# Index heads summed by ScalarE and GpSimd, selected heads normalised on ScalarE, first attention scores ahead of the recurrence's output

**Trace summary.** The page is one execution under the profiler, slowest core; times in us unless marked ns, Lnnn a source line. Parts: engine busy times, 40 slices in busy tenths (PEclk is TensorE's granted clock), DMA queues, the critical chain, the costliest instruction groups (busy, mean ns, idle before and its releaser), DMA issues.

```text
span 1516.6 us, 20230 instructions
## 1 busy us (share of the span) xinstructions
PE 1451.4 (96%) x7601; PEld 1179.8 (78%) x7601; DVE 621.9 (41%) x1156; ACT 586.9 (39%) x1135; POOL 604.1 (40%) x327
## 2 busy tenths in 40 slices
PE   6999999999999899999999898888999999999999
PEld 5787877878778778888886577777788888888887
DVE  1114104722533246666235889994413323323000
ACT  4112232724124346776242355344425334433110
POOL 2763543654346442332343342521044344444441
PEclk9999999999999999999999999996999999999999
DMA  6543521022234310011223231103022332233330
GB/s 190 115 96 98 125 97 51 2 64 83 75 115 130 111 42 30 29 37 57 70 70 127 69 91 56 56 1 111 1 83 84 97 97 90 90 97 97 92 116 28
DMA packets 78400, 120.28 MB, mean 79 GB/s; under 512 B 8448, under 2 KB 41392, under 8 KB 77936
## 3 DMA queue, kind: packets, MB, share of 16 engines
q1 hardware_dynamic: 76096, 114.21, 25.9%
q0 software_dynamic: 2208, 4.98, 1.2%
q10 hardware_dynamic: 16, 0.00, 0.0%
HBM read 114.95 MB, written 4.19 MB: 79 GB/s over the span
## 4 chain that ended last, share of the span: by engine, by line
PE 78%; issue 7%; POOL 4%; DVE 4%; ACT 2%; DVEq 2%; DMA 1%; POOLq 1%; ACTq 0%; SPq 0%
PE psum L1620 19%; PE psum L1622 19%; PE psum L1621 19%; PE psum L1666 6%; PE psum L1652 4%; POOL weight_low L457 3%; PE psum L1632 3%; PE psum L1599 1%; PE psum L1768 1%; PE psum L1967 1%; PE psum L2050 1%; PE psum L1755 1%; DVEq L1355 1%; DVEq L1357 1%; DMA x_tokens<-in_x 1%
## 5 line engine op out<-in xcount | busy, mean ns | idle before, releaser
L457 POOL TENSOR_TENSOR weight_low<-weight_raw,weight_high 128x1024 fp32r<-128x1024 f32 x188 | 457.5, 2437 | 690.1 <-ACT weight_high L666 347.6
L1620 PE MATMUL psum<-act_ring,weight_high 128*128 128x512 f32 x704 | 282.9, 402 | 1.2 <-DVE hg_q_f L1022 0.8
L1622 PE MATMUL psum<-act_ring,weight_low 128*128 128x512 f32 x704 | 279.0, 396 | 0.0
L1621 PE MATMUL psum<-act_ring,weight_high 128*128 128x512 f32 x704 | 278.7, 396 | 0.0
L666 ACT ACTIVATE weight_high<-weight_raw 128x1024 fp32r<-128x1024 f32 x104 | 110.0, 1060 | 388.2 <-PE psum L1622 379.1
L1620 PE MATMUL psum<-weight_high,act_ring 128*128 128x512 f32 x480 | 194.4, 405 | 7.4 <-DVE hg_q_f L1022 4.5
L1622 PE MATMUL psum<-weight_high,act_ring 128*128 128x512 f32 x480 | 190.9, 398 | 0.0
L1621 PE MATMUL psum<-weight_low,act_ring 128*128 128x512 f32 x480 | 190.8, 398 | 0.0
L1620 PEld LDWEIGHTS psum<-act_ring,weight_high 128*128 128x128 f32 x704 | 133.3, 189 | 37.2 <-issue 6.0
L1622 PEld LDWEIGHTS psum<-act_ring,weight_low 128*128 128x128 f32 x704 | 133.2, 189 | 33.6
L1621 PEld LDWEIGHTS psum<-act_ring,weight_high 128*128 128x128 f32 x704 | 133.2, 189 | 31.1
(11 more groups left out here) (330 smaller groups left out, 2195.6 us busy)
## 6 DMA issues: line engine op xcount, KB each, us to landing
weight_raw<-in_w_ffn_in SPq DMA_DIRECT2D x88, 256.0 KB
weight_raw<-in_even_w_in SPq DMA_DIRECT2D x32, 512.0 KB
weight_raw<-in_w_in SPq DMA_DIRECT2D x24, 512.0 KB
weight_raw<-in_w_ffn_out SPq DMA_DIRECT2D x22, 512.0 KB
weight_raw<-in_odd_w_in SPq DMA_DIRECT2D x20, 512.0 KB
weight_raw<-in_even_w_out SPq DMA_DIRECT2D x8, 512.0 KB
weight_raw<-in_odd_w_in SPq DMA_DIRECT2D x16, 256.0 KB
weight_raw<-in_odd_w_out SPq DMA_DIRECT2D x8, 512.0 KB
```

The costliest lines, as they stand in the source:

```text
L457: nc.gpsimd.tensor_tensor(WL[:, r], RAW[:, r], WH[:, r].bitcast(f32), ALU.subtract).then_inc(split_ready, 1)
L1620: mm(bank, hi_l, hi_r, start=start, stop=False, skip_group_check=True)
L1621: mm(bank, hi_l, lo_r, start=False, stop=False, skip_group_check=True)
L1622: return mm(bank, lo_l, hi_r, start=False, stop=stop, skip_group_check=True)
```

**Starting point.**

| | us |
|---|---|
| median of 3 runs | 1520.29 (1518.59 to 1520.96) |
| the profiled execution's own time | 1518.5 |
| span of its trace | 1516.6 |
| TensorE busy in the span | 1451.4 (96%) |
| DVE, ACT, POOL busy | 621.9, 586.9, 604.1 |

**Computes.**

```python
def second_block(x, mem, w_in, w_out, w_mem_kv, lb_logits, norm_mix, ...):
    h = rmsnorm(x, norm_mix)
    hq, hf, hi, hg, sq, sk, sv, iq, ik, iw, mq = split_in(h @ w_in)
    o_hg = hgrn2_mix(hq, hf, hi, hg, ...)       # gated linear recurrence, 4 heads of 128
    o_sa = dsa_mix(sq, sk, sv, iq, ik, iw, ...) # 4 heads of 64, each query sees its top 128 keys
    o_mem = mem_mix(mq, rmsnorm(mem), ...)      # 4 heads of 64 over 256 memory rows
    x = x + concatenate([o_hg, o_sa, o_mem]) @ w_out
    ...                                         # then the gated feed-forward layer

def dsa_mix(...):
    q, k = rmsnorm(q, q_gain), rmsnorm(k, k_gain)
    s = einsum('bqhd,bsd->bqhs', iq, ik)        # 8 index heads
    score = einsum('bqh,bqhs->bqs', iw, relu(s))
    _, idx = top_k(where(visible, score, -inf), 128)
    ...                                         # softmax attention over the chosen keys

def hgrn2_mix(q, f_logit, i, g, lb, out_gain):
    # S <- exp(decay) * S + k' v ; o = q' S + (masked q k) v
    return rmsnorm(o, out_gain) * silu(g)
```

**Change tried.** Line numbers of the program shift by some 20 between the two kernels. What each part does:

- ScalarE now takes the relu of an index head and then, in a second instruction, multiplies it by the head's weight (`RL`); GpSimd adds the heads into `SCO`, three heads ahead of each weight chunk of `hg_f`. VectorE only waits for 8, 16 and 24 sums. `take_hg(0)` stands after 5 rounds of tile 1, `take_hg(1)` after 9 rounds of tile 2.
- The 56 heads are normalised on ScalarE, one activation each (`sa_norm`, four calls of 14, in `hg_n` places 2 to 5). VectorE's wait for the squares moves from after level 2 to after level 1.
- Level 5 and 6 and the two turns of heads move in TensorE's list.
- VectorE does two rounds of tile 3 at each of the levels 0 to 5 and the last four (with the mask) in attention units 2 to 5; none stands between the last level and the copy of the keys.
- The last exponential is written in place of the cumulative sum, and its product stands after the copy of the keys.
- TensorE forms the scores of attention units 0 and 1 ahead of the recurrence's output. VectorE multiplies this output by the gate, ScalarE squares it, one reduction sums the squares (unit 6), GpSimd takes one power for 16, and VectorE multiplies by it in units 9 to 12.

```diff
@@ POOL
+            def index_adds(g):
+                for n in range(3 * g, 3 * g + 3):
+                    t, h = n // 8, n % 8
+                    k = P * (t + 2)
+                    pool.wait_ge(sem("index_relu"), n + 1)
+                    if h:
+                        before = RL[:, 0, 0:k] if h == 1 else SCO[:, t, 0:k]
+                        nc.gpsimd.tensor_tensor(SCO[:, t, 0:k], before, RL[:, n % 2, 0:k], ALU.add).then_inc(
+                            sem("index_added"), 2 if h == 1 else 1)
+                        nc.gpsimd.drain()
+            for g in range(2 * R):
+                index_adds(g)
+                split(CH["hg_f"] + R * (g // R + 1), 1, range(g % R, g % R + 1))
@@ ACT
+            def sa_norm(c):
+                if c == 0:
+                    act.wait_ge(sem("rstd_sa"), 1)
+                for n in range(14 * c, 14 * c + 14):
+                    src, t, a = sa_heads[n]
+                    last = nc.scalar.activation(src[:, t, a:a + HD], src[:, t, a:a + HD], ACT.Copy,
+                                                scale=RS[:, n:n + 1])
+                last.then_inc(sem("sa_normed"), 1)
                     nc.scalar.activation(RL[:, n % 2, 0:k], PS[:, 4 + n % 4, 0:k], ACT.Relu).then_inc(
-                        sem("index_relu"), 1)
+                        sem("index_free"), 1)
+                    nc.scalar.drain()
+                    nc.scalar.activation(RL[:, n % 2, 0:k], RL[:, n % 2, 0:k], ACT.Copy,
+                                         scale=I_W[:, n // 8 + 1, n % 8:n % 8 + 1]).then_inc(sem("index_relu"), 1)
@@ ACT, beside_hg(n)
-                if n in (5, 6):
-                    for k in range(4 * n - 20, 4 * n - 16):
+                if 2 <= n < 6:
+                    sa_norm(n - 2)
+                if n in (6, 7):
+                    for k in range(4 * n - 24, 4 * n - 20):
                         sa_feature(k)
@@ DVE, index stage
-            for n in range(24):
...
-                if n >= 8:
-                    top_rounds(0, range(n - 8, n - 7))
-                if n % 12 == 11:
-                    take_hg(n // 12)
+            dve.wait_ge(sem("index_added"), 8)
+            top_rounds(0, range(5))
+            take_hg(0)
+            top_rounds(0, range(5, 16))
+            dve.wait_ge(sem("index_added"), 16)
+            top_rounds(1, range(9))
+            take_hg(1)
@@ DVE, levels
-                if l < 2:
-                    top_rounds(1, range(11 + 3 * l, min(14 + 3 * l, 16)))
-                else:
-                    top_rounds(2, range((16 * l - 32) // 5, (16 * l - 16) // 5))
-                if l == 2:
+                if l < 6:
+                    top_rounds(2, range(2 * l, 2 * l + 2))
+                if l == 1:
                     dve.wait_ge(sem("sa_squared"), 4)
...
-                if l == 3:
-                    dve.wait_ge(sem("rstd_sa"), 1)
...
-                        v.tensor_tensor(four, four, RS[:, a:a + t * h].rearrange("p (t h) -> p t h", t=t).unsqueeze(
-                            3).to_broadcast((P, t, h, HD)), ALU.mult).then_inc(sem("sa_normed"), 1)
@@ DVE, attention units
+                u = s - SEC_FIRST
+                if u == 1:
+                    hg_take()
+                if 2 <= u < 6:
+                    top_rounds(2, range(10 + u, 11 + u))
+                if u == 6:
+                    hg_mean()
+                if 9 <= u < 13:
+                    hg_gate(u - 9)
@@ PE, attention units
                     if s == SEC_FIRST + 2:
-                        pe.wait_ge(sem("hg_gated"), 2)
+                        pe.wait_ge(sem("hg_squared"), 2)
                     pair_turn(s - 2)
+                if s == SEC_FIRST + 1:
+                    hg_out()
```

More of the change, by code:

```diff
@@ L645, in _ @@
             split(CH["hg_n"] + 2 * R, 1)
-            for h in range(4):
-                pool.wait_ge(sem("mean_hgo"), h + 1)
-                power(RS[:, 4 * h:4 * h + 4], SS[:, 4 * h:4 * h + 4]).then_inc(sem("rstd_hgo"), 1)
+            pool.wait_ge(sem("mean_hgo"), 1)
+            power(RS[:, 0:16], SS[:, 0:16]).then_inc(sem("rstd_hgo"), 1)
             split_around_norm("sec_out", "ffn")
@@ L756, in split_and_take @@
                 take(3)
+            sa_heads = [(S_N, t, HD * h) for t in range(NT) for h in range(8)]
+            sa_heads += [(S_N, t, 768 + HD * h) for t in range(NT) for h in range(4)]
+            sa_heads += [(MEMKV, t, HD * h) for t in range(2) for h in range(4)]
             def sa_squares(c):
-                heads = [(S_N, t, HD * h) for t in range(NT) for h in range(8)]
-                heads += [(S_N, t, 768 + HD * h) for t in range(NT) for h in range(4)]
-                heads += [(MEMKV, t, HD * h) for t in range(2) for h in range(4)]
                 nc.scalar.drain()
                 for n in range(14 * c, 14 * c + 14):
-                    src, t, a = heads[n]
+                    src, t, a = sa_heads[n]
                     dummy = G_S[:, n % 14 // 4, n % 4 // 2, HD * (n % 2):HD * (n % 2) + HD]
@@ L916, in _ @@
             split_ahead("sa_i")
+            act.wait_ge(sem("index_w_taken"), 1)
             for n in range(2 * R):
@@ L963, in _ @@
                 split_and_take("hg_n", i, G_N[:, :, 512 * i:512 * i + 512], beside_hg, (ACT.Identity, ACT.Silu)[i], "sec")
[L964 to L970, removed]
             for s in range(SEC_FIRST, SEC_FIRST + MEM_UNITS + SA_UNITS + 2):
                 pair_exp(s, SEC_FIRST, SEC_FIRST + MEM_UNITS + SA_UNITS)
+                if s == SEC_FIRST + 1:
+                    for h in range(4):
+                        act.wait_ge(sem("hg_taken"), h + 1)
+                        nc.scalar.activation(G_F[:, h, :], PS[:, 4 + h, :], ACT.Square).then_inc(sem("hg_squared"), 1)
             features("sec_y", G_HG)
@@ L1385, in _ @@
                                    ALU.max).then_inc(sem("hg_abs"), 1)
-            top_rounds(1, range(5))
+            top_rounds(1, range(9, 13))
             dve.wait_ge(sem("hg_ln"), 1)
@@ L1449, in _ @@
             differences(0)
-            top_rounds(1, range(5, 8))
+            top_rounds(1, range(13, 15))
             dve.wait_ge(sem("hg_zero"), 1)
@@ L1456, in _ @@
             products(NL)
-            top_rounds(1, range(8, 11))
+            top_rounds(1, range(15, 16))
+            dve.wait_ge(sem("index_added"), 24)
             for l in range(NL):
@@ L1961, in level @@
                         pe.wait_ge(sem("hg_weighted"), 4 * m - 4 + h + 1)
-                    if l >= 5 and l < NL:
-                        pe.wait_ge(sem("sa_features"), 4 * (l - 5) + h + 1)
+                    if l == 6:
+                        pe.wait_ge(sem("sa_features"), h + 1)
                     for t in range(NT):
@@ L2017, in _ @@
                 pe.wait_ge(sem("hg_weighted"), 4 * NL + h + 1)
+                pe.wait_ge(sem("sa_features"), 4 + h + 1)
                 for t in range(3):
```

123 lines of the change are left out of this document (54 added, 69 removed).

**After the run.** Run time went down by 1.6%.

The changed kernel takes 1495.70 us (median of 4 runs, 1493.90 to 1496.99) against 1519.44 for the kernel before (4 runs), a ratio of 0.9842 (95% interval 0.9825 to 0.9859): 23.7 us faster, where 19.2 were forecast. The profiled execution is the slowest of the four, 1496.99.

A forecast was written before the change was run, and what follows sets the result against it. TensorE, busy 96% of the span, was taken as the bound through its waits and half-clock stretches. Terms -7.4 + 2.1 + 11.6 - 7.4 - 7.4 - 2.5 - 8.2 = -19.2 gave 1501 us; own range 1495 to 1507, wider range 1489 to 1514.

The forecast's parts named there:

- D: Between last level and keys: rounds, mask and product leave VectorE's list, so the updates' wait shrinks and they run faster; -7.4.
- E: Attention scores ahead of the recurrence's output: the third unit's scores no longer wait 3.9; -2.5 (0 to -3.9).
- F: The tail's attention units: TensorE enters at the full clock and keeps it, VectorE's rounds set the units' pace; -8.2.
- A: Index stage: sums move to ScalarE and GpSimd, both waits at the blocks of `hg_f` and the slow stretch go; -7.4.
- Rival 3: GpSimd's adds block VectorE after all: +14, 1515 us; chance 0.04.
- B: Level 1: VectorE waits for the squares one level earlier, idles, and level 3 on TensorE comes late; +2.1 (0 to 4).
- C: Norms on ScalarE: new wait at block 1 of `hg_n`, +11.6; the wait at the turns of heads goes, -7.4.
- Rival 2: ScalarE's block is dearer, norms 0.4 to 0.5 each, second half meeting the turns: -6 to -14, about 1510; chance 0.09.
- rival 4: ScalarE's block is absent, mean early or norms short, so the 11.6 goes: -31, 1490 us; chance 0.05.
- Rival 1: The tail stays at the half clock because something ahead lets it fall again: sum -11.0, 1509 us; chance 0.20.
- rival 6: VectorE's rounds thin TensorE's work, so the clock stays low into the selected-key units: +4, 1524 us; chance 0.10.
- Rival 5: Index-stage gains are waited out at block 0 of `hg_n`; with the tail at half clock -2, no change; chance 0.03.

The follow-up runs named there:

- rounds_back: The changed kernel with the last four rounds of tile 3 and the mask put back between the last level and the key copies on VectorE: 1492.57 us.
- the zeros: The kernel before with 16 matmuls of zeros of 512 columns on TensorE ahead of the attention units' first values: 1509.84 us, -9.9.
- the late gate: The changed kernel with eight extra maxima on VectorE ahead of its gate multiplication in attention unit 1: median 1504.73 us, repeated 1511.45; without rounds in the units 1512.94.
- late_gate_again: The changed kernel with the same eight extra maxima ahead of the gate multiplication, run a second time: 1511.45 us (1508.59 to 1513.31).
- the first late gate: First series of the changed kernel with eight extra maxima on VectorE ahead of the gate multiplication: median 1504.73 us, four runs from 1499.72 to 1508.34.

**Why the prediction came out as it did.**

The forecast was right in sign, and in mechanism at most places; the exceptions are D's cause, and E and F taken as two. 1495.70 lies just inside the forecast's own range of 1495 to 1507. The sum was too small by 4.6, and 3.4 of these are in F.

- **A** held: -7.5 in the whole, and -7.9 by itself, for -7.4. GpSimd's adds took 1.30 at 512 columns (1.28 forecast), 1.02 and 0.74 at 384 and 256; ScalarE's scaled copy 0.73, not the relu's 0.6, with room to spare. VectorE was not blocked by the adds: a `max` over 384 columns takes 0.56 beside an add and without one. Rival 3 fell, and the step's 0 for operations that read one tensor held.
- **B and C** held in size: +2.4 and +4.5 against +2.1 and +4.2. The chain is the one that the step wrote down: its terms from the last square (946.4) to the end of the power give 968.2, and the norms start at 968.14. The new wait was 10.4 for 9.5; fourteen norms take 3.45 and not 2.8, so that a norm without a sum starts every 0.24, no faster than a square with one. The slow stretch behind it cost 1.4 (24 matmuls in 7.3, where 5.9 is the full clock), not 2.1. In four later kernels that differ from the changed one only behind this place the wait is 8.8: there level 3 runs at the half clock (5.44 for 3.81), and TensorE waits that much less for the same evacuation. Rival 2 was the right direction with a fifth of its size, rival 4 fell.
- **D** gave 0.9 more than forecast, but the step named the wrong cause in part, and that its number came out is in part luck. It took the four rounds' 6.4 out of the path; `rounds_back` put them and the mask there again without any wait. What VectorE gained there is room: level 6 on TensorE starts 13.3 ahead of the key turn (999.26 and 1012.56), 9.2 before (1001.79 and 1010.98), the mask takes 0.43 and not 2.54, and the product of 2.28 stands behind the copies. Which of the three would have done alone was not tried. An estimate from these rows: with the mask at 2.54 and the product ahead of the copies the 2.7 of idleness in `rounds_back` would turn into a wait of 1.7, and the 4.1 of room are about the rest of the 5.5.
- **E and F** are one thing, which the prediction split in two. E took 3.3 by itself, for 2.5: the 3.9 went, and 0.7 at the output is new. The step of F, "the level at entry seems to persist", is shown by the zeros (-9.9) and by the late gate (+15.8 and +20.4 for a wait of 5.2). The entry that counts is the one right at the units: a wait of 4.8 ahead of the updates cost 5.6 in all. What brought F its gain is thus most likely E's reorder, which takes the 3.9 away that stood just there; no run undoes this reorder alone.
- **F's size** was too small for three terms: a unit of VectorE was put at 2.9 by adding durations, while starts follow each other every 2.59 (three operations overlap by 0.1 each); the mask at 2.5, where it took 0.43; and unit 7's 1.9 on top, where all six units over the memory fit beside VectorE's 14.2 (1025.60 to 1039.78). These six took 13.8 and not 19.7. Other errors run against this: they took 21.2 before, not 22.8, and the units over selected keys up to 1068.69 gave 4.4, not 5.1. Rival 1 named what happens when there is such a wait just ahead of the units; rival 6 fell twice, for the clock stayed at 1.00 with VectorE's rounds in the units, and where it was low these cost nothing (1511.45 with them, 1512.94 without). Rival 5's sum, by its own terms, is -3.6 and not -2.
- The rule of the Trainium skill ("TensorE: Matmul & The Clock Gate", Part 1), that sustained activity releases the throttle, does not describe these rows: the units of `late_gate_again` run without a gap for 20 us at 0.50, and only the units over selected keys, near 1062, see it at 1.00 again. In the first late gate the clock did come back in such units, so the rule holds in some executions and not in others.

What stays open is why the same kernel with the same wait got its clock back some 4 us behind the wait in one execution and 33 us behind it in another; the runs show that it happens, with the times between, and no more.

**What to carry to other kernels.**

A stretch of small matmuls is worth guarding at its entrance: a wait of 5 us just ahead of it cost 9 to 20 here, one of 4.8 ahead of denser work 5.6. An offload pays by where the new owner has idle time and by what stands behind it in that list: the same 56 norms cost 10.4 of waiting ahead of an evacuation and 2.4 around an exponential. When a wait is moved up in a list, go through what stands behind it before you price it, for the thing waited for may itself hang on one of these.

**What the runs showed of the hardware.**

- A mask of 512 columns (one input, reduced output) on VectorE takes 0.43 with GpSimd idle and took 2.54 beside a subtraction of GpSimd: it started at 1012.46, 0.1 behind the subtraction (1012.38, for 2.34), and ended 0.3 behind its end. The Trainium skill ("SBUF — State Buffer", "Who interferes with whom") names fast modes beside two-input operations as takers of the lock; the two numbers agree with it, though no run shows which mode the mask took.
- The clock's return is not the same in each execution: mean granted clocks of 0.975 to 0.986 for one kernel, and 1499.7 to 1513.3 us. It is so in layers that no edit touches as well: from 540 to 620 us, behind waits of 1.2 and 1.8, the clock was 0.98, 0.94 and 0.83 in three kernels with the same instructions there, and the last of these lost 8 us by it.
- Zeros in bf16 count as work for the clock: with 16 matmuls of them it was at 1.00 where it was at 0.50 without.
